# New tokens' attention: cached rows loaded whole, three buffers, sequences written out, wide gate weights in two pieces

**Profile.** How to read it: one execution, slowest core, us unless ns; L and a number is a source line. 1 busy time by engine, 2 the same in 40 slices (tenths; PEclk the granted TensorE clock), 3 DMA queues, 4 the chain that set the end, 5 groups by cost and what they waited for, 6 DMA issues and landing times. The chain is left out here.

```text
span 2435.5 us, 39785 instructions
## 1 busy us (share of the span) xinstructions
PE 2312.4 (95%) x13280; PEld 1931.3 (79%) x13280; DVE 1433.5 (59%) x3078; ACT 1083.6 (44%) x2438; POOL 451.3 (19%) x337
## 2 busy tenths in 40 slices
PE   6999999999998899999999999999999988779998
PEld 6987987987986777877788888887898888557775
DVE  4766666676666433433753887742666666577532
ACT  4555545455456222423422433423667777442221
POOL 2054054044045000000311343301000000001100
PEclk9999999999999899999999999999999999989999
DMA  3322421421414633310144223223334346993310
GB/s 122 102 74 72 129 74 65 127 78 64 131 55 158 205 112 121 109 68 12 58 175 154 85 81 118 83 85 107 73 92 108 85 124 145 244 254 126 118 54 22
DMA packets 190497, 260.01 MB, mean 107 GB/s; under 512 B 33687, under 2 KB 127023, under 8 KB 188296
## 3 DMA queue, kind: packets, MB, share of 16 engines
q1 hardware_dynamic: 190344, 258.01, 34.9%
HBM read 192.46 MB, written 69.29 MB: 107 GB/s over the span
## 5 line engine op out<-in xcount | busy, mean ns | idle before, releaser
L853 PE MATMUL bank<-wh,uH 128*128 128x512 f32 x704 | 274.4, 390 | 0.6 <-ACT sqr L940 0.6
L854 PE MATMUL bank<-wl,uH 128*128 128x512 f32 x704 | 274.0, 389 | 0.0
L855 PE MATMUL bank<-wh,uL 128*128 128x512 f32 x704 | 273.9, 389 | 0.0
L1793 ACT ACTIVATE sc<-sc,nmx 128x128 f32<-128x128 f32 (+1 forms) x384 | 169.7, 443 | 104.7 <-DVE nmx L1883 103.5
L2817 PE MATMUL bank<-uH,wxh 128*128 128x364 f32 (+1 forms) x504 | 166.3, 330 | 2.1 <-ACT raw L2436 1.3
L2030 PE MATMUL bank<-kT,qT 128*128 128x128 f32 (+1 forms) x768 | 163.5, 336 | 4.0 <-ACT qT L1759 4.0
L2818 PE MATMUL bank<-uL,wxh 128*128 128x364 f32 (+1 forms) x504 | 165.6, 329 | 0.0
L2819 PE MATMUL bank<-uH,wxl 128*128 128x364 f32 (+1 forms) x504 | 165.6, 329 | 0.0
L853 PEld LDWEIGHTS bank<-wh,uH 128*128 128x128 f32 x704 | 132.2, 188 | 28.4 <-issue 1.0
L855 PEld LDWEIGHTS bank<-wh,uL 128*128 128x128 f32 x704 | 132.2, 188 | 27.5
L854 PEld LDWEIGHTS bank<-wl,uH 128*128 128x128 f32 x704 | 132.2, 188 | 27.4
(11 more groups left out here) (393 smaller groups left out, 5540.1 us busy)
## 6 DMA issues: line engine op xcount, KB each, us to landing
mix<-scratch_acum SPq DMA_DIRECT2D x32, 512.0 KB, 3.8
yin<-scratch_yT SPq DMA_DIRECT2D x16, 1024.0 KB, 4.8
wr<-in_a_in_w SPq DMA_DIRECT2D x16, 1024.0 KB, 7.5
wx<-in_m_in_w SPq DMA_DIRECT2D x24, 512.0 KB, 4.0
scratch_q<-rot SPq DMA_DIRECT2D x48, 256.0 KB, 2.0
scratch_u<-ub SPq DMA_DIRECT2D x48, 256.0 KB, 2.9
u<-scratch_u SPq DMA_DIRECT2D x24, 512.0 KB, 5.1
qn<-scratch_q SPq DMA_DIRECT2D x46, 256.0 KB, 3.6
```

The source lines that it names most:

```text
L853: pe.matmul(bank[:, t % 3, :], high, whigh, start=(k == 0), stop=False)
L854: pe.matmul(bank[:, t % 3, :], high, wlow, start=False, stop=False)
L855: last = pe.matmul(bank[:, t % 3, :], low, whigh, start=False, stop=(k == KT - 1))
L1793: last = act.activation(v, v, ACT.Exp, bias=nmx[:, sl, head(j, x):head(j, x) + 1], accum_out=mxs[:, sl, AH + head(j, x):AH + head(j, x) + 1])
```

**Timings so far.**

| | before |
|---|---|
| median of 3 runs | 2428.45 us (2427.39 to 2432.61) |
| profiled execution, its own time | 2437.34 us |
| its span | 2435.5 us |
| TensorE (PE) busy | 2312.4 us, 95% of the span |
| VectorE (DVE) / ScalarE (ACT) busy | 1433.5 us (59%) / 1083.6 us (44%) |
| DMA over the span | 260.01 MB, 107 GB/s mean |

**Task.**

```python
DILATION_GROUPS = ((128, 1), (512, 4), (2048, 16))     # (window, dilation); 4 KV heads of 64
# cache_kv_g{1,2,3}: (8 sequences, min(window, 1024) rows, 2 (key, value), 4, 64), float32
def dilated_attend(q, kv_groups, rows_groups):
    for gi in range(N_DGROUPS):
        window, dil = DILATION_GROUPS[gi]
        k, v = kv_groups[gi]                           # cached rows, then the 8 new ones
        idx = rows_groups[gi][:, None] - dil * jnp.arange(window // dil + 1)[None, :]
        kg, vg = jnp.take(k, idx, axis=1), jnp.take(v, idx, axis=1)
        s = jnp.einsum('bqkrd,bqjkd->bqkrj', qg, kg)
        lse = jax.nn.logsumexp(s, axis=-1)
        o = jnp.einsum('bqkrj,bqjkd->bqkrd', jnp.exp(s - lse[..., None]), vg)
        ...
    wts = jax.nn.softmax(jnp.stack(lses, axis=0), axis=0)
    return jnp.sum(jnp.stack(outs, axis=0) * wts[..., None], axis=0)

def ple_add(h, p_i, ple_w_i, gate_w_i, ple_norm_i):     # the wide gate weights: gate_w_i, 1024 x 1024
    gate = jax.nn.sigmoid(rms_norm(h, ple_norm_i) @ gate_w_i)
    return h + gate * (p_i @ ple_w_i)
```

**Modification.** Keys and values of a cached row come in one call, as whole rows of 2 KB, and the four consecutive rows that a partition holds of the second and third groups are one piece in the source; for the third group, partitions 0 to 63 now hold rows 0 to 3 of each 16 and partitions 64 to 127 rows 4 to 7, and the mask follows. A third buffer (`ck2`, `nk2`) lies in space that the prompt's attention and, later, the wide gate weights use. Sequence d+3 is asked for when the values of sequence d have been used. The loop over the sequences is written out on all engines. The wide gate weights come as rows 5 to 7, ahead of the sequences, and rows 0 to 4, after the values of sequence 5; their split into high and low parts goes in that order.

```diff
--- before.py
+++ after.py
@@ -91,7 +91,7 @@
     for r in range(4):
         parts.append(np.where(((t % 4) == r) & (4 * k + r >= t), 0, NEG))
     for a in range(4):
-        parts.append(np.where((2 * a + k // 64) == t, 0, NEG) + 0.0 * k)
+        parts.append(np.where((a + 4 * (k // 64)) == t, 0, NEG) + 0.0 * k)
     c["smask"] = np.concatenate([p + np.zeros((P, p.shape[1])) for p in parts], 1)
     return {n: np.ascontiguousarray(v, np.float32) for n, v in c.items()}
 
@@ -229,6 +229,8 @@
         hT6 = placed("hT6", 153440, [P, 2, KT, P], FR)
         gs6 = placed("gs6", 161632, [P, 2, 512])
         kn0 = placed("kn0", 146048, [P, KVH * HD])
+        ck2 = placed("ck2", 51200, [P, 9, 2 * KVH * HD])
+        nk2 = placed("nk2", 93696, [NGR * DSEQ, 2 * KVH * HD])
 
         gain = keep("gain", [P, D])
         u = keep("u", [P, 2, D])
@@ -1110,6 +1112,7 @@
 
         f5 = {n: sem("last_" + n) for n in """e_in e_ready w_ready third y_ready t_full t_ready
             full added low_ready""".split()}
+        WIDE = (5, 6, 7, 0, 1, 2, 3, 4)
         in5 = tile_landed
         BEFORE5 = 16 * NT
         hp_landed = wx_landed + decay_landed[0:1]
@@ -1204,12 +1207,12 @@
 
         def wide_high(act, k):
 
-            act.wait_ge(wg_landed[0], X0 + 16 * (k + 1))
+            act.wait_ge(wg_landed[0], X0 + (16 if k > 4 else 32))
             act.activation(wgh6[:, k, :], wg6[:, k, :], ACT.Copy, scale=gk[:, LAST0, k:k + 1]).then_inc(wh_ready, 1)
 
         def wide_low(dve, k):
 
-            dve.wait_ge(wh_ready, W6 + k + 1)
+            dve.wait_ge(wh_ready, W6 + WIDE.index(k) + 1)
             dve.scalar_tensor_tensor(wgl6[:, k, :], wg6[:, k, :], gk[:, LAST0, k:k + 1], wgh6[:, k, :].bitcast(F32),
                                      ALU.mult, ALU.subtract).then_inc(wl_ready, 1)
 
@@ -1482,7 +1485,7 @@
                     return
                 for k in range(KT):
                     if t == 0 and x == 0:
-                        pe.wait_ge(wl_ready, W6 + k + 1)
+                        pe.wait_ge(wl_ready, W6 + WIDE.index(k) + 1)
                     high, low = (h_tile(t)[:, y, k, :] for y in range(2))
                     whigh, wlow = wgh6[:, k, cs], wgl6[:, k, cs]
                     pe.matmul(bank[:, x, :], high, whigh, start=(k == 0), stop=False)
@@ -1558,10 +1561,7 @@
 
         def sequences(eng, body):
 
-            with eng.Fori(0, NSEQ // 2 - 2) as i:
-                for d in range(2):
-                    body(i, d)
-            for d in range(NSEQ - 4, NSEQ):
+            for d in range(NSEQ):
                 body(None, d)
 
         def rows4(table, i, un, hi):
@@ -1578,6 +1578,18 @@
                 res, at = turn_of(i, 4, 2 * j + hi), 0
             return x[bass.ds(res, 1), at:at + 64, :].rearrange("r p n -> (r p) n")
 
+        def cached(d):
+
+            return ck2[:, :, :] if d % 3 == 2 else ck[:, d % 3, :, :]
+
+        def newest(d):
+
+            return nk2[:, :] if d % 3 == 2 else nk[:, d % 3, :]
+
+        def cache_landed(d):
+
+            return (ck_landed[0], ck_landed[1], vp_landed[0])[d % 3], (0, 0, 96)[d % 3] + 112 * (d // 3 + 1)
+
         def first_rows(sp):
 
             for hi in range(2):
@@ -1614,20 +1626,19 @@
 
             caches = [a[f"cache_kv_g{g}"].rearrange("s t c h d -> s t (c h d)") for g in (1, 2, 3)]
 
-            def load_sequence(i, d, part):
-
-                sl, one = d % 2, bass.ds(turn_of(i, 2, d), 1)
-                landed = (ck_landed, vp_landed)[part]
-                cs = slice(part * KVH * HD, (part + 1) * KVH * HD)
-                c1, c2, c3 = (c[one].rearrange("s t n -> (s t) n") for c in caches)
-                sp.dma_start(ck[:, sl, 0, cs], c1[:, cs]).then_inc(landed[sl], 16)
-                sp.dma_start(ck[:, sl, 1:5, cs], c2.rearrange("(i r) n -> i r n", r=4)[:, :, cs]).then_inc(landed[sl], 16)
+            def load_sequence(d):
+
+                landed, _ = cache_landed(d)
+                to, own = cached(d), newest(d)
+                c1, c2, c3 = (c[d] for c in caches)
+                sp.dma_start(to[:, 0, :], c1).then_inc(landed, 16)
+                sp.dma_start(to[:, 1:5, :], c2.rearrange("(i r) n -> i r n", r=4)).then_inc(landed, 16)
                 for hi in range(2):
-                    sp.dma_start(ck[64 * hi:64 * hi + 64, sl, 5:9, cs],
-                                 c3.rearrange("(i r) n -> i r n", r=16)[:, hi:8:2, cs]).then_inc(landed[sl], 16)
+                    sp.dma_start(to[64 * hi:64 * hi + 64, 5:9, :],
+                                 c3.rearrange("(i r) n -> i r n", r=16)[:, 4 * hi:4 * hi + 4, :]).then_inc(landed, 16)
                 for g in range(NGR):
-                    sp.dma_start(nk[g * DSEQ:(g + 1) * DSEQ, sl, cs],
-                                 s["kv"][bass.ds(turn_of(i, 2 * DSEQ, SEQ + d * DSEQ), DSEQ), part, g, :]).then_inc(landed[sl], 16)
+                    sp.dma_start(own[g * DSEQ:(g + 1) * DSEQ, :].rearrange("t (c n) -> t c n", c=2),
+                                 s["kv"][SEQ + d * DSEQ:SEQ + (d + 1) * DSEQ, :, g, :]).then_inc(landed, 16)
 
             def body(i, un, kind, before, nth):
                 g, sl = un // PT, un % 2
@@ -1653,7 +1664,7 @@
                     ks = slice(2 * WO5.index(un), 2 * WO5.index(un) + 2)
                     sp.dma_start(wo5[:, ks, :], a["a_out_w"][0].rearrange("(k p) n -> p k n", p=P)[:, ks, :]).then_inc(w5_landed, 16)
                 if un >= UN - 2:
-                    load_sequence(None, un - (UN - 2), 0)
+                    load_sequence(un - (UN - 2))
                 if un > 1:
                     sp.wait_ge(f4["pv_done"], turn_of(i, 16, 8 * (un - 1)))
                 alone(sp)
@@ -1667,41 +1678,33 @@
 
             units4(sp, body)
             store(None, UN - 2)
-            for d in range(2):
-                load_sequence(None, d, 1)
             store(None, UN - 1)
             wg_src = a["ple_gate_w"][1].rearrange("(k p) n -> p k n", p=P)
 
+            def load_wide(ks):
+
+                sp.dma_start(wg6[:, ks, :], wg_src[:, ks, :]).then_inc(wg_landed[0], 16)
+
             def sample(i, d):
-                one = bass.ds(turn_of(i, 2, d), 1)
-                sp.wait_ge(wg_landed[0], turn_of(i, 32, X0 + 16 * d))
-                alone(sp)
-                sp.dma_start(wg6[:, one, :], wg_src[:, one, :]).then_inc(wg_landed[0], 16)
-                sp.wait_ge(f4["so_full"], turn_of(i, 2, d + 1))
-                alone(sp)
-                if d < NSEQ - 2:
-                    load_sequence(i, d + 2, 1)
+                sp.wait_ge(f4["so_full"], d + 1)
+                if d + 3 < NSEQ:
+                    load_sequence(d + 3)
+                if d == NSEQ - 3:
+                    sp.wait_ge(wg_landed[0], X0 + 16)
+                    load_wide(slice(0, 5))
                 elif d == NSEQ - 2:
                     load_merge(sp, 1)
-                else:
+                elif d == NSEQ - 1:
                     load_row(sp, 0)
                     sp.dma_start(wp6[:, :, :], a["ple_w"][1].rearrange("(k p) n -> p k n", p=P)).then_inc(e["p_landed"], 16)
                     load_row(sp, 1)
                     load_row(sp, 2)
-                sp.wait_ge(f4["so_ready"], turn_of(i, 2, d + 1))
-                alone(sp)
-                sp.dma_start(s["os"][bass.ds(turn_of(i, 2, d), 1), :, :].rearrange("s p d -> (s p) d"),
-                             osb[:, d % 2, :]).then_inc(os_stored[d % 2], 16)
-                if d < NSEQ - 4:
-                    sp.wait_ge(f4["ktr_full"], turn_of(i, 14, 7 * (d + 3)))
-                    alone(sp)
-                    load_sequence(i, d + 4, 0)
-
+                sp.wait_ge(f4["so_ready"], d + 1)
+                sp.dma_start(s["os"][d, :, :], osb[:, d % 2, :]).then_inc(os_stored[d % 2], 16)
 
             sp.wait_ge(f4["pv_done"], HP * UN)
-            for d in range(2):
-                sp.wait_ge(f4["ktr_full"], 7 * (d + 1))
-                load_sequence(None, d + 2, 0)
+            load_sequence(2)
+            load_wide(slice(5, KT))
             sp.wait_ge(ub_stored[0], 64 * (UN // 2))
             sp.wait_ge(ub_stored[1], 64 * (UN // 2))
             sp.wait_ge(stored3[0], 16 * ((UNITS3 + 1) // 2))
@@ -1844,11 +1847,11 @@
                 if d == NSEQ - 2:
                     y_high(act, 0)
                     act.wait_ge(f4["qzs_ready"], NSEQ)
-                    for k in range(KT // 2):
+                    for k in WIDE[0:3]:
                         wide_high(act, k)
                 if d == NSEQ - 1:
                     merge_exp(act, 1)
-                    for k in range(KT // 2, KT):
+                    for k in WIDE[3:]:
                         wide_high(act, k)
 
             sequences(act, sample)
@@ -2057,8 +2060,9 @@
             def turn_keys(i, d, batches):
 
                 sl = d % 2
+                keys, own_keys = cached(d), newest(d)
                 if 0 in batches:
-                    pe.wait_ge(ck_landed[sl], turn_of(i, 112, 112 * (d // 2 + 1)))
```

(12 more changed lines are left out.)

**Effect.** Change in run time: +0.47%.

The change made the kernel slower: 2439.82 us (median of 7 runs, 2438.81 to 2445.57) against 2429.94 us before in the same comparison, a ratio of 1.0047 with an interval of 1.0029 to 1.0065. That is about 10 us, and 24 us above the prediction.

A forecast was written before the change was run, and what follows sets the result against it. The prediction took transfers at 220 GB/s to bound the sequences of new tokens. TensorE's own pace returning for four or five sequences gave about 13 us, less about 1 us given back: 12 us less, 2416 us, range 2409 to 2424 us.

The forecast's parts named there:

- That the transfers bound the sequences before: Sequences of new tokens: transfers set the pace, 13.1 us a sequence at 220 GB/s; five took 63.43 us, 12.7 each.
- That they ran at 220 GB/s because of their 1 KB pieces: Middle of the sequences: full DMA engines move only 220 GB/s because keys and values come as 1 KB halves of a row.
- That 2.36 MB would take 7.4 us: A sequence's cached rows, in pieces of 2 to 8 KB: estimated 7.4 us at 319 GB/s, fitting in TensorE's 10.04 us.
- That TensorE alone needs 10.04 us for a sequence: Sequences of new tokens: TensorE left alone takes 10.04 us each; that pace should return for four or five, about 13 us less.
- the waits of VectorE and ScalarE that give some back behind: From 2145 us: VectorE busiest, 12.15 us of 15, with first merge and splits; that work stays, about 1 us given back.
- The way to the other side: Loads wanted one sequence after issue miss 10 us; 13 us or more a sequence, 2431 us; slower by over 0.2%: chance 0.05.

**Why the prediction was wrong.**

The main cause of the slowdown: the third group's cached rows go to 64 neighbouring partitions, and there a piece of 8 KB takes 608 ns (median) where the second group's pieces, to all 128, take 313 ns. With that a sequence lands about 12.6 us after it is asked for, while the change asks for it only one sequence ahead, 9.8 us. Written to the even and the odd partitions, with nothing else altered, the changed kernel took 2425.63 us, 0.26% below before in place of 0.47% above it, a piece of either group took 309 ns, and TensorE's waits for cached rows fell from 10.9 to 1.3 us.

- **That the transfers bound the sequences before** was right: with the third group's destination corrected in the kernel before, and nothing else, it took 2426.54 us, 0.9976 of before's time, and TensorE no longer waited for cached rows.
- **That they ran at 220 GB/s because of their 1 KB pieces** was wrong, and all the rest hung on it. In that same kernel, still with 1 KB pieces, a piece took 46 ns in place of 72 (medians), and the DMA engines had time to spare: a busy share of 0.90 at 277 GB/s in place of 1.12 at 220 GB/s. With all partitions used, larger pieces gain little: 8 KB takes 309 ns against eight times 46, 368 ns. The limit was where the pieces went, and the change left that as it was.
- **That 2.36 MB would take 7.4 us** was a term sized by the 319 GB/s of a window that also loaded the merge's 4 KB rows, and these go to all 128 partitions. In the changed kernel a sequence's packets, begun with the DMA engines idle, took 10.4 us to move and 12.6 us from the first issue to TensorE's use. With the even and odd partitions they moved in 7.6 us and were there after 9.7 us, which just fits.
- **That TensorE alone needs 10.04 us for a sequence** was right (9.81 us), and so were the waits of VectorE and ScalarE that give some back behind: in the corrected kernel the longest waits in the sequences are 4.5 us for VectorE and 4.6 us for ScalarE.
- **The way to the other side** was named: a load issued only one sequence ahead that does not fit, with 13 us a sequence. It came: five sequences took 63.67 us. Its time of 2431 us was too low for two reasons. The recorded execution of before had slow sequences (63.43 us for five; 59.74 us in a second trace of it), so that it showed more to gain, and less to lose, than the typical run had. And a loss in the prompt's attention was not seen: VectorE waits 2.1 us for a store that now queues behind twice the cached bytes, part of the 2.6 us lost by the time the sequences begin.

There is a structural side. Before, keys and values came apart, each asked for as soon as its half of a buffer was read, close to two sequences ahead; the DMA engines were full, and a late transfer seems to have cost only its share of the throughput. Three buffers of whole rows sound like more, but a buffer is free only when its values have been used, and the load then has a single sequence to arrive in. That the shorter time ahead is what a slow load runs into is read from the traces; a kernel that keeps the slow load and only asks for it earlier was not tried.

**What to carry to other kernels.**

When the DMA engines are full at a low rate, look at single packets by size and destination before blaming their size: here two kinds of packets of the same length, with durations of one to two, pointed to where they went. Where a transfer has 64 partitions, try every second one of all 128; here that halved the third group's durations. And count how far ahead a buffer is asked for, not how many buffers there are; a long load in a queue in order also delays the small ones behind it.

**What was not expected of the hardware.**

Two transfers to every second of 128 partitions, 64 each, ran at the rate of a transfer to all (309 ns for 8 KB, above 400 GB/s), and two to 64 neighbouring ones at half of it (608 ns), although each pair covers the same 128 partitions. Pieces of 1 KB, taking 46 ns, came within a sixth of the rate of pieces of 8 KB. And two executions of the kernel before differed in the stretch with full DMA engines more than before it: the same five sequences took 59.74 and 63.43 us. Two traces do not show why.
